# Alternating reads for the moving operands of the large products, and three products of 256 columns in the folded FFNs

**Profiler page.** The page is one execution under the profiler, slowest core; times in us unless marked ns, Lnnn a source line. Parts: engine busy times, 40 slices in busy tenths (PEclk is TensorE's granted clock), DMA queues, the critical chain, the costliest instruction groups (busy, mean ns, idle before and its releaser), DMA issues.

```text
span 2631.2 us, 42140 instructions
## 1 busy us (share of the span) xinstructions
PE 2577.9 (98%) x16543; PEld 2358.0 (90%) x16543; DVE 1771.7 (67%) x2180; ACT 1388.4 (53%) x1931; POOL 254.4 (10%) x387
## 2 busy tenths in 40 slices
PE   7999999999999999999999999999999999999998
PEld 6889999899988998888889888988988888999887
DVE  6859865665666886667667766666666666687665
ACT  3654447543544665445445654554554454575643
POOL 4231012100100121001001100100110010022000
PEclk8999999999999999999999999999999999999999
DMA  9649954475555445555554365565465555554553
GB/s 367 210 150 368 357 165 135 136 256 179 203 198 194 154 145 181 197 192 185 192 191 153 113 228 191 183 204 195 169 205 194 197 185 191 176 169 136 185 191 128
DMA packets 349407, 509.63 MB, mean 194 GB/s; under 512 B 9413, under 2 KB 302364, under 8 KB 345180
## 3 DMA queue, kind: packets, MB, share of 16 engines
q1 hardware_dynamic: 344080, 494.89, 54.9%
q0 software_dynamic: 4384, 12.00, 1.3%
q10 hardware_dynamic: 812, 0.91, 0.1%
HBM read 505.93 MB, written 1.84 MB: 193 GB/s over the span
## 4 chain that ended last, share of the span: by engine, by line
PE 86%; DVE 5%; ACT 4%; issue 2%; DMA 1%; POOL 0%; DVEq 0%; ACTq 0%; SPq 0%
PE B L641 20%; PE B L642 10%; PE Y L604 9%; PE Y L606 9%; PE Y L605 9%; PE B L604 8%; PE B L605 8%; PE B L606 8%; ACT w_hi L1456 1%; DVE w_lo L2020 1%; DVE M L2030 1%; DMA M<-in_w_ada 1%; ACT junk L1467 1%; PE B L979 1%; PE B L1101 0%
## 5 line engine op out<-in xcount | busy, mean ns | idle before, releaser
L2020 DVE TENSOR_TENSOR w_lo<-raw,w_hi 128x2048 fp32r<-128x2048 f32 (+1 forms) x412 | 936.4, 2273 | 220.1 <-ACT w_hi L1456 219.9
L1456 ACT ACTIVATE w_hi<-raw 128x2048 fp32r<-128x2048 f32 (+1 forms) x425 | 803.8, 1895 | 432.5 <-PE B L642 259.8
L641 PE MATMUL B<-h_both,w_hi 128*128 128x512 f32 x2304 | 809.9, 394 | 0.0
L642 PE MATMUL B<-h_both,w_lo 128*128 128x256 f32 x2304 | 646.3, 281 | 0.0
L641 PEld LDWEIGHTS B<-h_both,w_hi 128*128 128x128 f32 x2304 | 432.6, 188 | 97.9
L642 PEld LDWEIGHTS B<-h_both,w_lo 128*128 128x128 f32 x2304 | 434.5, 189 | 1.7
L604 PE MATMUL B<-h_both,w_hi 128*128 128x256 f32 x1356 | 385.6, 284 | 1.0 <-DVE w_lo L2020 0.7
L605 PE MATMUL B<-h_both,w_hi 128*128 128x256 f32 x1356 | 382.4, 282 | 0.0
L606 PE MATMUL B<-h_both,w_lo 128*128 128x256 f32 x1356 | 382.2, 282 | 0.0
L2030 DVE TENSOR_TENSOR xn<-B,xn 128x256 f32<-128x256 f32 (+1 forms) x296 | 114.3, 427 | 345.9 <-ACT xn L1461 337.7
L604 PE MATMUL Y<-w_hi,a_hi 128*128 128x512 f32 x812 | 308.1, 379 | 0.0
(11 more groups left out here) (376 smaller groups left out, 3510.8 us busy)
## 6 DMA issues: line engine op xcount, KB each, us to landing
raw<-in_ffn_w_in SPq DMA_DIRECT2D x176, 1024.0 KB, 5.0
raw<-in_ffn_w_out SPq DMA_DIRECT2D x88, 1024.0 KB, 4.8
raw<-in_w_gate_up SPq DMA_DIRECT2D x44, 1024.0 KB, 5.7
M<-in_w_ada SPq DMA_DIRECT2D x37, 1024.0 KB, 8.7
raw<-in_hgrn_w_in SPq DMA_DIRECT2D x32, 1024.0 KB, 5.3
raw<-in_w_down SPq DMA_DIRECT2D x22, 1024.0 KB, 4.9
raw<-in_w_in SPq DMA_DIRECT2D x14, 1024.0 KB, 5.5
raw<-in_diff_w_in SPq DMA_DIRECT2D x12, 1024.0 KB, 5.1
```

The source lines that it names most:

```text
L641: pe.matmul(B[banks[c]], hi[:, s], h_both[:, k, :, :].rearrange("p a b -> p (a b)"), start=k == 0, stop=False)
L642: mm = pe.matmul(B[banks[c]][:, 0:S], lo[:, s], h_hi[:, k, :], start=False, stop=k == KD - 1)
L1456: act.activation(w_hi[st.n % RING][:, 0:n], raw[st.r % RING][:, 0:n], ACT.Copy).then_inc(unit_rounded, 1)
L2020: dve.tensor_tensor(w_lo[s][:, 0:n], raw[st.r % RING][:, 0:n], w_hi[s][:, 0:n].bitcast(F32), ALU.subtract).then_inc(unit_split, st.step("" ...
```

**Timings so far.**

| what | value |
|---|---|
| time, median of 3 runs | 2633.45 us (2633.26 to 2634.46) |
| profiled execution, its own time | 2633.02 us |
| its span in the profile | 2631.2 us |
| TensorE busy | 2577.9 us, 98% of the span, 16543 products |
| weight loads of TensorE busy | 2358.0 us, 90%, 16543 |
| VectorE busy | 1771.7 us, 67% |
| ScalarE busy | 1388.4 us, 53% |
| mean granted TensorE clock | 0.995 |
| DMA | 509.63 MB, 194 GB/s on average |
| share of TensorE in the chain that ended last | 86% |

**Computes.**

```python
D_MODEL = 1024
SEQ = 256
D_FF = -(-8 * D_MODEL // (3 * 256)) * 256      # 2816, as D_FF_2

def swiglu_2(x, w_in, w_out):
    g, u = jnp.split(x @ w_in, 2, axis=-1)
    return (jax.nn.silu(g) * u) @ w_out

def second_block(x, norm_gains, ffn1_w_in, ffn1_w_out, ffn2_w_in, ffn2_w_out, ...):
    h = x
    for i in range(DEPTH_2):                    # 4
        gn = norm_gains[i]
        h = h + 0.5 * rmsnorm_2(swiglu_2(rmsnorm_2(h, gn[0]), ffn1_w_in[i], ffn1_w_out[i]), gn[1])
        hn = rmsnorm_2(h, gn[2])
        ...                                     # m: hgrn2, diff attention or pool mixer of hn
        h = h + rmsnorm_2(m, gn[3])
        h = h + 0.5 * rmsnorm_2(swiglu_2(rmsnorm_2(h, gn[4]), ffn2_w_in[i], ffn2_w_out[i]), gn[5])
    return h
```

**Patch.** The products that move tokens read them alternately from the two halves of the tokens (`tokens_of`); for this the layout of the tokens becomes tile by tile, hi and lo side by side (`h_both`). The products that move 256 weight columns read them alternately from the two halves of the row (`by`, `alternating`). `stationary_wide` goes, with its two joins on VectorE and its two moves on ScalarE; the folded FFNs use `stationary`, three products of 256 columns. Results now stand in shuffled order in PSUM, and what reads them puts them back (`shuffled`, `halves`). The products of `uq` and `ukv` go on reading in a row, and the down products read as before.

```diff
-        h_both = sb("h_both", [P, KD, 2, S], F32R)
-        h_hi, h_lo = (h_both[:, :, i, :] for i in range(2))
+        h_both = sb("h_both", [P, KD, NT, 2, P], F32R)
+        h_hi, h_lo = (h_both[:, :, :, i, :] for i in range(2))
...
+        def alternating(v):
+            return v.rearrange("p (two n) -> p n two", two=2)
+
+        def shuffled(v):
+            return v.rearrange("p (n two) -> p two n", two=2)
+
+        def halves(v):
+            return v.rearrange("p (two n) -> p two n", two=2)
...
+            def tokens_of(v):
+                return v.rearrange("p t j -> p j t")
...
-                        mm = mm3(o[:, c * S:c * S + S], hi[:, s], lo[:, s], h_hi[:, k, :], h_lo[:, k, :],
+                        mm = mm3(o[:, c * S:c * S + S], hi[:, s], lo[:, s], tokens_of(h_hi[:, k]), tokens_of(h_lo[:, k]),
                                  k == 0, k == kt - 1)
...
-            def stationary_wide(banks, name, halfway=None):
-
-                hi, lo = unit()
-                for c in range(2):
-                    if halfway and c:
-                        halfway()
-                    for k in range(KD):
-                        s = slice(k * CH + c * P, k * CH + c * P + P)
-                        pe.matmul(B[banks[c]], hi[:, s], h_both[:, k, :, :].rearrange("p a b -> p (a b)"), start=k == 0, stop=False)
-                        mm = pe.matmul(B[banks[c]][:, 0:S], lo[:, s], h_hi[:, k, :], start=False, stop=k == KD - 1)
-                mm.then_inc(unit_multiplied, st.step(name, unit_multiplied))
-
-            def moving(os, name, n, lh, ll, kt, stride, halfway=None):
+            def moving(os, name, n, lh, ll, kt, stride, halfway=None, by=lambda v: v):
...
-                            mm = mm3(o, lh[:, k, t * P:t * P + P], ll[:, k, t * P:t * P + P], hi[:, s], lo[:, s],
+                            mm = mm3(o, lh[:, k, t, :], ll[:, k, t, :], by(hi[:, s]), by(lo[:, s]),
                                      k == 0, k == kt - 1)
...
-                        s, rows_of = slice(k * n, k * n + n), slice(t * P, t * P + P)
+                        s = slice(k * n, k * n + n)
+                        rounded, rest = alternating(hi[:, s]), alternating(lo[:, s])
...
-                            mm = mm3(out, h_hi[:, k, rows_of], h_lo[:, k, rows_of], hi[:, s], lo[:, s], k == 0, k == KD - 1)
+                            mm = mm3(out, h_hi[:, k, t, :], h_lo[:, k, t, :], rounded, rest, k == 0, k == KD - 1)
...
-                    if wide(p, tag):
-                        stationary_wide(GATE_BANKS, f"{p}.{tag}.gate")
-                        pe.wait_ge(vector_step, st.at(f"{p}.{prev}.up_joined", back))
-                        stationary_wide(UP_BANKS, f"{p}.{tag}.up")
-                    else:
-                        stationary(B[0], f"{p}.{tag}.gate")
-                        pe.wait_ge(vector_step, st.at(f"{p}.{prev}.{'up_joined' if folded(p) else 'mul'}", back))
-                        stationary(B[1], f"{p}.{tag}.up")
+                    stationary(gate_bank(p, tag), f"{p}.{tag}.gate")
+                    pe.wait_ge(vector_step, st.at(f"{p}.{prev}.mul", back))
+                    stationary(B[1], f"{p}.{tag}.up")
...
-                    tt(tmp[:, 2 * S:4 * S], tmp[:, 0:2 * S], gate_scaled if wide(p, tag) else B[1], ALU.mult)\
+                    tt(halves(tmp[:, 2 * S:4 * S]), shuffled(tmp[:, 0:2 * S]), shuffled(B[1]), ALU.mult)\
                         .then_inc(vector_step, st.step(f"{p}.{tag}.mul"))
```

More of the change, by code:

```diff
@@ L246, in program, with by_tile, tile_first, shuffled_pair @@
         B = [b[:, :] for b in B]
+        def by_tile(v):
+            return v.rearrange("p k (t j) -> p k t j", t=NT)
+        def tile_first(v):
+            return v.rearrange("p (t k j) -> p k t j", t=NT, k=2)
+        a_both = [by_tile(v[:, :, :]) for v in (a_hi, a_lo)]
+        act_parts = [tile_first(v[:, 0:2, :].rearrange("p a b -> p (a b)")) for v in (a_hi, a_lo)]
+        last_rows = [h_both[:, i].rearrange("p t a j -> p (t a j)") for i in range(2)]
+        last_parts = [tile_first(v) for v in last_rows]
+        def alternating(v):
[4 more added lines that the diff above has]
+            return v.rearrange("p (two n) -> p two n", two=2)
+        def shuffled_pair(v):
+            return v.rearrange("p (h n two) -> p h two n", h=2, two=2)
+        def halves_pair(v):
+            return v.rearrange("p h (two n) -> p h two n", two=2)
         def sem(name):
@@ L334, in program @@
         dstat = m([4, 32])
-        o_hi = [a_hi[:, 0:2, :]] + [h_hi[:, 2 * u:2 * u + 2, :] for u in range(1, 4)]
-        o_lo = [a_lo[:, 0:2, :]] + [h_lo[:, 2 * u:2 * u + 2, :] for u in range(1, 4)]
+        o_hi = [a_both[0][:, 0:2]] + [h_hi[:, 2 * u:2 * u + 2] for u in range(1, 4)]
+        o_lo = [a_both[1][:, 0:2]] + [h_lo[:, 2 * u:2 * u + 2] for u in range(1, 4)]
         lamrow = m([4, HD])
@@ L349, in pooled_parts @@
             if g == POOL_ORDER[0]:
-                return a_hi[:, 0:2, :], a_lo[:, 0:2, :]
-            return h_hi[:, 2 * g:2 * g + 2, :], h_lo[:, 2 * g:2 * g + 2, :]
+                return a_both[0][:, 0:2], a_both[1][:, 0:2]
+            return h_hi[:, 2 * g:2 * g + 2], h_lo[:, 2 * g:2 * g + 2]
         rows_c, ident_c = tmp[:, 0:P], tmp[:, P:P + 8]
@@ L407, in modulated, with gate_bank @@
             return p in ("F0", "M1", "F1")
-        def wide(p, tag):
-            return folded(p) and tag in ("second", "loop")
+        def gate_bank(p, tag):
+            return B[3 if folded(p) and tag in ("second", "loop") else 0]
         def unscaled(p):
@@ L596, in _ @@
             pe.sem_inc(unit_multiplied, RING)
-            def alternating(v):
-                return v.rearrange("p (two n) -> p n two", two=2)
+            def tokens_of(v):
+                return v.rearrange("p t j -> p j t")
             def mm3(o, lh, ll, rh, rl, first, last):
@@ L810, in stationary_half @@
                     s = slice(k * CH + c * P, k * CH + c * P + P)
-                    mm = mm3(o[:, c * S:c * S + S], hi[:, s], lo[:, s], h_hi[:, k, :], h_lo[:, k, :], k == 0, k == KD - 1)
+                    mm = mm3(o[:, c * S:c * S + S], hi[:, s], lo[:, s], tokens_of(h_hi[:, k]), tokens_of(h_lo[:, k]), k == 0, k == KD - 1)
                 if name:
@@ L818, in moving_half @@
                     s = slice(k * CH, k * CH + CH)
-                    mm = mm3(o[:, t * CH:t * CH + CH], h_hi[:, k, t * P:t * P + P], h_lo[:, k, t * P:t * P + P],
-                             hi[:, s], lo[:, s], k == 0, k == KD - 1)
+                    mm = mm3(o[:, t * CH:t * CH + CH], h_hi[:, k, t, :], h_lo[:, k, t, :],
+                             alternating(hi[:, s]), alternating(lo[:, s]), k == 0, k == KD - 1)
                 if name:
@@ L830, in body @@
                     if folded(p):
-                        pe.wait_ge(vector_step, st.at(f"{p}.{prev}.gate_joined", back))
+                        pe.wait_ge(vector_step, st.at(f"{p}.{prev}.scaled", back))
                     else:
                         pe.wait_ge(scalar_step, st.at(f"{p}.{prev}.silu", back))
-                    if wide(p, tag):
-                        stationary_wide(GATE_BANKS, f"{p}.{tag}.gate")
-                        pe.wait_ge(vector_step, st.at(f"{p}.{prev}.up_joined", back))
-                        stationary_wide(UP_BANKS, f"{p}.{tag}.up")
-                    else:
-                        stationary(B[0], f"{p}.{tag}.gate")
-                        pe.wait_ge(vector_step, st.at(f"{p}.{prev}.{'up_joined' if folded(p) else 'mul'}", back))
-                        stationary(B[1], f"{p}.{tag}.up")
+                    stationary(gate_bank(p, tag), f"{p}.{tag}.gate")
+                    pe.wait_ge(vector_step, st.at(f"{p}.{prev}.mul", back))
+                    stationary(B[1], f"{p}.{tag}.up")
                 def down(tag, prev, back, first):
                     pe.wait_ge(vector_step, st.at(f"{p}.{prev}.act", back))
-                    into_y(f"{p}.{tag}.down", a_hi, a_lo, first, False)
+                    into_y(f"{p}.{tag}.down", *act_parts, first, False)
                 def last_inputs(t, i):
@@ L856, in halfway @@
                         spread_inverse(p, B[2])
-                    stationary_wide(GATE_BANKS, f"{p}.second.gate", halfway)
+                    stationary(gate_bank(p, "second"), f"{p}.second.gate", halfway=halfway)
                 else:
@@ L863, in ffn @@
                     for t in range(NT):
-                        mm = pe.transpose(B[6][:, c * S + t * P:c * S + t * P + P],
-                                          tmp[:, 2 * S + t * CH + c * P:2 * S + t * CH + c * P + P], ident[:, :])
+                        mm = pe.transpose(B[6][:, t * S + c * P:t * S + c * P + P],
+                                          tmp[:, 2 * S + c * S + t * P:2 * S + c * S + t * P + P], ident[:, :])
                 mm.then_inc(tensor_step, st.step(f"{p}.first.turned"))
@@ L868, in ffn @@
                     pe.wait_ge(scalar_step, st.at(f"{p}.inverse.ev"))
```

(107 more changed lines are left out.)

35 lines of the change are left out of this document (14 added, 21 removed).

**Forecast.** The prediction took TensorE, busy 98% of the span, to bound the kernel where the change acts. It summed 2633 - 56 (triples) - 62 (other 256-column products) + 8 (given back) = 2523 us, range 2496 to 2585 us.

**After the run.** The kernel now needs 2.4% less time.

The changed kernel takes 2570.7 us (median; 2570.18 to 2572.43) against 2633.36 us of the kernel before: ratio 0.9762, 95% interval 0.9746 to 0.9779. That is 63 us faster; the prediction had 110 us.

What follows compares the result with a forecast made beforehand.

Steps and rivals of the forecast that it cites:

- TensorE bounds the kernel, and the distance of the starts is the price: Where the change acts, TensorE is busy 98% of the span; in FFN loops the distance between starts prices a product.
- Reading in a row costs 8 to 10%, whatever the width: In the FFN loops, reading in a row adds about 8 to 10%, in proportion to columns, with no fixed product cost.
- An alternating product of 256 columns costs about 109 ns: Estimate for 256-column products read alternately: 109 ns, just above half a down product (108 ns), against 119 ns in a row.
- 56 us on the triples: Folded FFNs: 2304 pairs of 351 ns become three products of 327 ns together, a gain of 24 ns each, 56 us.
- A product of 256 columns is held near 119 ns by its weight load, alternating or not: Strongest rival: triples cost 357 ns instead of 351, 14 us more, giving 2647 us; chance of slower 0.04.
- price of an alternating product, 6912 + 6012 of them: 109 ns per 256-column product, in the triples replacing 2304 pairs and in 6012 products of other large groups.
- price of a pair before, mean of 2304: Folded FFNs before: a pair of 512 and 256 columns read in a row takes 351 ns, from 22 in 7.73 us.
- given back to waits: Some 8 us lost to stretches waiting for DMA or vector chains and to strided readers of PSUM.
- VectorE and ScalarE are off the path: In the folded FFNs, the joins and moves leave VectorE and ScalarE, off the path; no gain was booked for them.

**Why the prediction was right on the direction and too large in size.**

**The main cause.** The time falls because the products that bound the kernel read their moving operand (the one that is streamed past the weights held in TensorE) alternately from two halves and no longer in a row. With that alone, and the wide pair of 512 and 256 columns kept, the kernel took 2555.1 us against 2633.6. With three products of 256 columns (a triple) alone in place of the pair, read in a row, it took 2652.2 us. The change joins a part that gains 78 us with a part that costs 16 us in its presence (19 us without it), and lands at 2570.7 us.

**"TensorE bounds the kernel, and the distance of the starts is the price": right.** In the FFN loops that had the wide pair, its 768 columns took 351 ns as a pair and 335 ns as a triple; the loop shortened by just that.

**"Reading in a row costs 8 to 10%, whatever the width": right in kind, a little high.** In one trace after the change, products of 260 columns in a row took 120 ns each, and the alternating ones of 256 directly behind them 111. In a row, 512 columns of tokens took 232 ns on average before; alternating they took 219, so reading in a row cost 6% there. For 256 columns it cost 9%, 118.9 against 109.2 ns, where the weight load does not hide a part of it. VectorE and ScalarE are not the reason: in a row a product took 118.9 ns with both busy and with both idle. The new layout of the tokens is not it either: the products that move weights, whose layout stays, fell from 119 to 112 ns too (medians of 2304). Nothing here shows what the read in a row waits for.

The Trainium skill states in "SBUF — State Buffer", section "Door 1: The DMA port swizzle", that SBUF has lines of 16 bytes and that every access which crosses to a new line pays. By this rule a read that jumps between two halves would be the slower one; the trace shows the reverse for this operand, 111 against 120 ns, and the measurement decides.

**"An alternating product of 256 columns costs about 109 ns": the step that failed.** It costs 112 ns. The prediction took the price from half a product of 512 columns, 108 ns, so it took all of the price for columns. But each product first loads its weights, and in a stream of short products the load of 128 weight columns sets a least distance of 112 ns: with 192 and with 128 columns moved it stayed at 112 ns, and with 64 weight columns 256 columns fell to 109 ns. Directly behind a product of 512 columns the floor does not show: there 192 columns took 82 ns and 256 columns 109, both with all 128 weight columns. The estimate was the true price of the columns, under a floor that the slower reads had hidden.

The prediction also booked 56 us on the triples. By its own prices they had nothing of their own to give: it put the 768 columns of a pair, at the price per column of the 512-column products that read alternately before, at 324 ns, and a triple at 327. Measured, the alternating pair took 328 ns and the triple 335.

The Trainium skill, "TensorE: Matmul & The Clock Gate", section "Back-to-back issue gap", gives N / 2.4 + 2.5 ns for one product by itself at the fast clock and says that in a stream the distance is set by the product and the weight load together; by that formula 256 columns take 109.2 ns and 512 take 215.8 ns, as an estimate. The trace agrees with the formula, and that in streams: 109.2 ns with 64 weight columns, 216 ns for the 512-column products that the change leaves alone, at a granted clock of 1.00 (2.4 GHz) in these stretches. For a stream the section has about 81 ns at 128 columns and 131 ns at 512; here they took 112 and 216 ns, and the measurement decides. Its section "LDWEIGHTS" has P / 1.2, from which 128 weight columns take 107 ns, an estimate; the floor measured here is 112.

**"A product of 256 columns is held near 119 ns by its weight load, alternating or not", the counter-case: the right mechanism at another size.** The prediction turned it down because the price in a row grew with the columns. That showed only that at 119 ns the read was the larger of the two; it said nothing of a floor just below. The trace of before had the floor in plain sight in products that the prediction did not look at: in the attention, products of only 64 columns with 128 weight columns start 111 ns apart (median of the 192 in this row).

```profile
L979 PE MATMUL B<-M x192: 221/275/422, 97.0 to 472.3; 128*128 128x64 f32 x192
```

**The sum, term by term.** The shortfall is 110 - 63 = 47 us.

| term | forecast | measured | part of the shortfall |
|---|---|---|---|
| price of an alternating product, 6912 + 6012 of them | 109 ns | 112 ns | 12924 x 3 = 39 us |
| price of a pair before, mean of 2304 | 351 ns | 349 ns | 2304 x 2 = 5 us |
| given back to waits | 8 us | 11.5 us | 3.5 us |

The rows add up to 47.5 us. That they come so close is in part luck: the prices are whole nanoseconds, and one nanosecond in the first row is 13 us. The second row comes from one stretch of 22 pairs taken for all. The third is the growth of all gaps in which the next product starts over 300 ns later, less 110 ns each: 69.6 us before, 81.1 us after. Three waits of TensorE that grew (us in total, times, the longest) show where a part of it lies:

```profile
PE B L1274 <- ACT tmp L1864: 5.5, 3, 1.9
...
PE Y L1181 <- DVE M L2034: 3.6, 2, 1.8
PE Y L723 <- DVE x L2076: 3.6, 12, 0.3
```

The first two, in the differential attention and in the hgrn mixer, were 3.6 and 2.4 us before. The third waits for the residual at the end of a sublayer, and was not among TensorE's waits before.

**"VectorE and ScalarE are off the path": right.** With the alternating read and the wide pair back, VectorE worked 94 us more than in the changed kernel, and the kernel was 16 us faster.

**What to carry to other kernels.**

A product has two prices, one for the columns that it moves and one for the weights that it loads, and the larger one shows; before you scale a price down with the columns, look in the trace for products with few columns and see where their distance stops falling. Where the same weights are multiplied with two moving operands, keep the wide product: it pays for one weight load where two narrow ones pay for two (here 328 ns against 335). And when a change has two parts, price them apart: here the better kernel is the change without its second part.

**What the runs showed of the hardware that was not expected.**

In a stream in which each product loads 128 weight columns, products that move 128, 192 and 256 alternating float32 columns all start 112 ns apart; with 64 weight columns, 256 columns start 109 ns apart. Directly behind a product of 512 columns, the next product starts 82 ns after one of 192 columns and 109 ns after one of 256, with the same load of 128 weight columns. A moving float32 operand is read faster in turn from two halves (512 bytes apart for the 256 weight columns, 1,024 bytes for the tokens) than in a row: 109 to 112 against 119 to 120 ns for 256 or 260 columns, and 219 against 232 ns for 512 columns of tokens.
